# A two-layer mixing and mixture-of-experts block: second token tile of the last shared down half and scatter placed later, output projection waiting block by block, choice matrix by broadcast

**Trace summary.** One profiled execution on the slowest core, in us unless ns is written; L12 is line 12 of the kernel. 1 busy time (PEld: TensorE's weight loads), 2 busy tenths in 40 slices (PEclk: granted clock), 3 DMA queues, 4 the chain that ended last, 5 costly groups with the idle time before them and its releaser, 6 DMA issues.

```text
span 1694.0 us, 22275 instructions
## 1 busy us (share of the span) xinstructions
PE 1636.9 (97%) x8224; PEld 976.1 (58%) x8224; DVE 781.1 (46%) x2039; ACT 395.7 (23%) x955; POOL 108.1 (6%) x169
## 2 busy tenths in 40 slices
PE   3999999999999999999989999999999999999996
PEld 3866888664444444444476778886544444444442
DVE  6465787353433333343254536753433333343334
ACT  1455321021111111111125642101111111111110
POOL 0122110020000000000011211002000000000000
PEclk8999999999999999999999999999999999999998
DMA  9754677389999999999666425754999999999991
GB/s 361 263 205 167 227 261 284 130 327 420 422 421 422 422 421 422 422 422 422 263 215 232 169 100 211 272 202 184 421 421 421 422 422 421 422 423 422 422 421 52
DMA packets 128256, 549.67 MB, mean 324 GB/s; under 512 B 7616, under 2 KB 14528, under 8 KB 79040
## 3 DMA queue, kind: packets, MB, share of 16 engines
q1 hardware_dynamic: 103008, 499.14, 73.2%
q10 hardware_dynamic: 24608, 47.58, 7.8%
q0 software_dynamic: 576, 2.10, 0.3%
HBM read 547.75 MB, written 1.05 MB: 324 GB/s over the span
## 4 chain that ended last, share of the span: by engine, by line
PE 91%; DVE 3%; DMA 3%; issue 1%; ACT 1%; POOL 0%; POOLq 0%; DVEq 0%; ACTq 0%; SPq 0%
PE pb L613 38%; PE pb L980 25%; PE pb L1024 13%; PE pb L1003 7%; DMA experts<-in_ws_down 2%; DMA ring<-in_ada_w 1%; PE pb L760 1%; PE pb L771 1%; PE pb L669 1%; PE pb L902 1%; PE pb L787 1%; PE pb L993 1%; PE pb L991 1%; PE pb L666 1%; DVE acc L1361 0%
## 5 line engine op out<-in xcount | busy, mean ns | idle before, releaser
L980 PE MATMUL pb<-experts,ring 128*64 128x512 f32 x2016 | 451.8, 594 | 0.1
L613 PE MATMUL pb<-uT,ring 128*128 128x256 f32 x1408 | 320.3, 381 | 0.0
L980 PEld LDWEIGHTS pb<-experts,ring 128*64 128x64 f32 x2016 | 144.8, 137 | 286.6 <-issue 258.4
L613 PEld LDWEIGHTS pb<-uT,ring 128*128 128x128 f32 x1408 | 264.9, 190 | 40.2 <-issue 3.2
L1024 PE MATMUL pb<-experts,ring 128*64 128x512 f32 x1008 | 233.8, 598 | 0.9 <-ACT ring L1093 0.9
L1799 DVE TENSOR_TENSOR ring<-ring,pb 128x256 f32<-128x256 f32 x64 | 27.0, 421 | 373.4 <-ACT ring L1221 373.4
L1817 DVE SCALAR_TENSOR_TENSOR y_half<-pb,gate_of,y_half 128x512 fp32r<-128x512 f32 x124 | 93.1, 751 | 173.8 <-ACT y_half L1232 173.8
L613 PEld LDWEIGHTS pb<-choose,u_half 128*128 128x128 f32 x1024 | 126.0, 190 | 51.8 <-issue 51.7
L1232 ACT ACTIVATE y_half<-pb,gate_of 128x512 fp32r<-128x512 f32 x124 | 85.3, 688 | 268.8 <-PE pb L1024 268.8
L1024 PEld LDWEIGHTS pb<-experts,ring 128*64 128x64 f32 x1008 | 67.7, 136 | 128.8 <-issue 127.4
L613 PE MATMUL pb<-choose,u_half 128*128 128x256 f32 x1024 | 138.9, 289 | 2.3 <-DVE choose L1741 2.3
(11 more groups left out here) (184 smaller groups left out, 1324.5 us busy)
## 6 DMA issues: line engine op xcount, KB each, us to landing
experts<-in_w_gate SPq DMA_DIRECT2D x62, 2048.0 KB, 17.4
experts<-in_w_up SPq DMA_DIRECT2D x62, 2048.0 KB, 21.9
experts<-in_w_down SPq DMA_DIRECT2D x62, 2048.0 KB, 19.5
ring<-in_w_in SPq DMA_DIRECT2D x26, 2048.0 KB, 10.4
experts<-in_ada_w ACTq DMA_DIRECT2D x20, 2048.0 KB, 9.4
ring<-in_ada_w SPq DMA_DIRECT2D x8, 1024.0 KB, 13.2
ring<-in_w_br_b SPq DMA_DIRECT2D x4, 1024.0 KB, 7.6
ring<-in_w_br_c SPq DMA_DIRECT2D x4, 1024.0 KB, 13.6
```

The costliest lines, as they stand in the source:

```text
L613: ins = mm(dst, lhs(k), rhs(k), start=(k == 0), stop=(k == n - 1))
L980: ins = mm(pb[64 * e:64 * e + 64, 2, :], xg[:, k % HALF_K, o:o + CAP], expert(l, slot, e, last)[:, 0:2, k * F:(k + 1) * F], start=(k == 0) ...
```

**Old kernel.**

| what | value |
|---|---|
| median of three runs | 1696.32 us |
| the profiled execution's own time | 1696.21 us |
| its span | 1694.0 us |
| TensorE matmul busy | 1636.9 us (97%) |
| VectorE busy | 781.1 us (46%) |
| ScalarE busy | 395.7 us (23%) |
| HBM read | 547.75 MB, 324 GB/s over the span |

**Computes.**

```python
for l in range(DEPTH):
    ...
    y = token_mixing(u, w_in[l], ..., w_out[l])      # ends in merged @ w_out
    x = layer_norm(ALPHA * x + (1 + g1) * y, ln1_g[l], ln1_b[l])
    u = x * (1 + sc2) + sh2
    y = moe_ffn(u, ...)
    x = layer_norm(ALPHA * x + (1 + g2) * y, ln2_g[l], ln2_b[l])

def moe_ffn(...):
    ...
    h = silu(u @ w_gate[e]) * (u @ w_up[e]) * gates[e]
    routed = sum over e of h @ w_down[e]
    shared = (silu(u @ ws_gate) * (u @ ws_up)) @ ws_down
    return routed + shared
```

**Modification.**

`shared_down` and `scatter` take the tiles that they are to do. In the last pair both do tile 0 only; tile 1's part stands in `scatter_last`, behind tile 0's two last matmuls. The last pair's rows are kept in `yacc` instead of `uT`. `mix_out` waits for the merged blocks one at a time in its first product, and for the modulation's read ahead of its last product. The first choice of a layer is made by two instructions over 256 columns instead of eight over 64.

```diff
-        last_rows = uT[:].rearrange("p k n -> p (k n)")[:, 0:D]
+        last_rows = yacc[:, 0, :]
...
             def mix_out(l):
-                pe.wait_ge(merged_done, NGB * (l + 1))
-                pe.wait_ge(mod_read, ada_order.index(own_ada[l][-1]) + 1)
...
-                        contract(pb[:, 4 + 2 * half + t, :], lambda k: mergedT[:, k, t * P:(t + 1) * P],
-                                 lambda k: w[:, k, :], KD).then_inc(y_done, 1)
+                        if half and t:
+                            pe.wait_ge(mod_read, ada_order.index(own_ada[l][-1]) + 1)
+                        for k in range(KD):
+                            if not half and not t:
+                                pe.wait_ge(merged_done, NGB * (l + 1) - KD + k + 1)
+                            ins = mm(pb[:, 4 + 2 * half + t, :], mergedT[:, k, t * P:(t + 1) * P], w[:, k, :],
+                                     start=(k == 0), stop=(k == KD - 1))
+                        ins.then_inc(y_done, 1)
...
-            def shared_down(l, half, begin):
+            def shared_down(l, half, begin, tiles=range(NT)):
...
-                for t in range(NT):
+                for t in tiles:
...
-                if half:
+                if half and t == NT - 1:
                     ins.then_inc(sh_down, 1)
...
-                def scatter(n, parity, begin=False):
+                def scatter(n, parity, begin=False, tiles=range(NT)):
...
-                        for t in range(NT):
+                        for t in tiles:
...
                     for t in range(NT):
+                        if t:
+                            shared_down(l, 1, False, (t,))
+                            scatter(NP - 1, 1 - parity, tiles=(t,))
                         for half in range(2):
...
-                    elif last or before_last:
-                        shared_down(l, int(last), False)
+                    elif before_last:
+                        shared_down(l, 0, False)
+                    elif last:
+                        shared_down(l, 1, False, (0,))
...
-                        scatter(i * 4 + q, (q + 1) % 2, begin=p == 1)
+                        scatter(i * 4 + q, (q + 1) % 2, begin=p == 1, tiles=(0,) if last else range(NT))
...
             def choice(l, e0):
...
+                if isinstance(e0, int) and e0 == 0:
+                    for t in range(NT):
+                        ins = v.tensor_tensor(choose[:, t, :].rearrange("p (e s) -> p e s", e=4),
+                                              slots[:].unsqueeze(1).to_broadcast([P, 4, CAP]),
+                                              places_of[:, t, 0:4].unsqueeze(2).to_broadcast([P, 4, CAP]), ALU.is_equal)
+                else:
```

More of the change, by code:

```diff
@@ L1737, in choice @@
             def choice(l, e0):
[L1739 to L1742, removed]
+                if isinstance(e0, int) and e0 == 0:
[4 more added lines that the diff above has]
+                else:
+                    for t in range(NT):
+                        for e in range(4):
+                            ins = v.tensor_scalar(choose[:, t, CAP * e:CAP * (e + 1)], slots[:], column(place, t, e0 + e), None,
+                                                  ALU.is_equal)
                 ins.then_inc(choose_ready[l], 1)
```

**Forecast.** TensorE was taken to set the order almost everywhere, so its shortened waits count: output projection -2.8 us, choice nothing, experts' tail -5.0 us, together -7.8 us, giving 1688.5 us, range 1686.3 to 1691.2.

**Outcome.** The edit saved 0.65% of the run time.

| | before | after |
|---|---|---|
| median | 1696.2 us (4 runs, 1695.73 to 1697.21) | 1685.18 us (4 runs, 1684.98 to 1686.12) |
| ratio after/before | | 0.9935, 95% interval 0.9923 to 0.9947 |
| the profiled execution's own time | 1696.21 us | 1686.12 us |
| its span | 1694.0 us | 1684.3 us |
| TensorE matmul busy | 1636.9 us | 1635.6 us |

The kernel is 11.0 us faster. The profiled execution of after is the slowest of its four, so that the two traces show 9.7 us of it. TensorE does the same 8224 matmul records in 1.3 us less of busy time; the rest of what went is waiting.

The account below looks back on a forecast made before the run.

Parts of the forecast that it names:

- The output projection: Before it in each layer: waiting per merged block removes 1.4 us and brings the expert loads forward; -2.8 us in sum.
- The tail's moved work: End of each layer's experts: half of shared down and scatter, 1.85 + 1.03 us, moves behind tile 0's last matmuls; -5.0 us.
- waiting for the hidden rows: Last pair's transposes: could start at about 1666.5, but VectorE delivers their rows only at 1666.74; costs 0.2 to 0.4 us.
- Tile 1 was in time: Experts' tail: tile 1's products come about 4.5 us after tile 0's first; VectorE first has six 0.7 us operations.
- The choice in two wide instructions: Start of each expert stage: may save half a microsecond per layer, waited for later at the shared down load; counted as nothing.
- The strongest way to no gain: Tail and projection: tile 1 arrives after VectorE is free, loads do not move; about 1696.5 us; within 0.2% given 0.05.

**Why the prediction was right or wrong.**

Forecast was 1688.5 us (1686.3 to 1691.2) and faster; measured was 1685.18 us, faster, and outside the range, 1.1 us below its lower end. Of the 11.0 us gained, 7.8 were forecast. **The main cause of the outcome is that tile 1's share of shared down and scatter no longer stands ahead of tile 0's last products: the tail part alone took the kernel from 1696.63 to 1689.41 us**, 7.2 us, of which 5.2 are the moved work (2.63 us in layer 0 and 2.59 in layer 1 by the traces). The output projection, which now waits for the merged blocks one at a time, is the second, 3.8 us when changed alone.

- *The tail's moved work (tile 1's shared down and scatter), forecast 5.0 us.* The mechanism and the sum were right, 5.2 us; the working behind the sum was off twice, and the two errors cancel. The time from the start of shared down half 0 to the last products fell from 25.82 to 23.19 us in layer 0 and from 25.79 to 23.20 in layer 1. Forecast was half of the records' durations, 1.85 + 1.03 us, less 0.2 to 0.4 us of waiting for the hidden rows. From start to start the four records of shared down saved 1.72 us (3.54 to 1.82 in layer 1) and the four of scatter 0.89 (2.00 to 1.11), 0.27 less than the halves. The wait did not come: VectorE ended the hidden rows at 1659.70 and the transposes started at 1659.93, 1.82 us after shared down, when tile 0's four records of it alone take about that. Tile 1 was in time, as forecast: it was complete about 2.7 us before VectorE wanted it.
- *What the shorter wait between the layers does to TensorE's clock, not in the forecast at all.* This is the step that failed: the sum took the tail at 5.0 us, 2.5 in each layer, and put what TensorE does behind the shortened wait at nothing. Measured alone, the tail was worth 7.2 us. With the tail changed in layer 1 alone the kernel took 2.5 us less, with both 7.2 us less, so layer 0's is worth 4.7, 2.1 more than its 2.6 us of moved work. Before, TensorE waited 3.89 us for the norm of the first tile, and came out of it at a granted clock of 0.50 (1.2 GHz); with the tail changed alone it waited 1.25 us and the clock stayed at 1.00 (2.4 GHz). The stretch from layer 0's last products to the rotation product early in layer 1 took 26.2 us then, against 27.8, 28.0, 28.2, 29.0 and 29.2 us in the five traces with the full wait of 3.89 us (mean 28.4): 2.2 us, which is what was missing. It all lies behind the transposes' start: up to there it is 7.59 us in each of these traces, though with the tail moved eight more records stand in it. The two runs' difference of 4.7 us agrees in size, if not sharply: their intervals are over 3 us wide, and 3.6 us for each layer is inside them. That the clock was up behind the short wait and down behind the long one is what the traces show side by side; that the length of the wait decides it is argued. With the long wait filled with 14 products that nobody reads, and nothing else changed, TensorE got a new idle time of 4.15 us and the kernel lost 3.7 us, so that run leaves the causal step unproven. The Trainium skill, "TensorE: Matmul & The Clock Gate", section "The HAM clock gate", says that the array is gated to 1.2 GHz once idle and released by activity; the traces agree, with 1.97 us for eight transposes after the long wait and 1.09 after the short one.
- *The same in the complete change.* Its traced execution kept the clock only through the transposes (1.09 us) and lost it for the next 32 records (3.28 us, granted 0.58), behind waits of 1.25 and 1.73 us that were the same with the tail alone. So the stretch took 27.4 us, 1.0 below the mean of 28.4 and not 2.2: the short wait did not keep the clock up in each execution. The other three executions were 0.8 to 1.1 us faster; that they kept the clock longer would explain it, but it was not traced. Their mean granted clock over the whole span was 0.994, 0.997 and 0.997 against 0.993, which agrees but doesn't say where: from 30 to 40 us, too, it was 0.61 in the kernel before and 1.00 in another trace.
- *The output projection, forecast 2.8 us.* The mechanism was right and the size too small by 0.5 us in the traces and 1.0 by the medians. The wait of 1.39 us went, and with it 0.15 us between the product before it and its first (start to start 3.46 instead of 5.00 us), and another 0.1 us in the first product: 1.65 us in layer 0, 1.66 in layer 1, 3.3 in the traces. That this would move the expert loads and so be kept to the stage's end was right: changed alone, it led by 2.32 us before the experts of layer 0 and by 2.28 near their end (0.73 us of both from the start of the execution).
- *The choice in two wide instructions, counted as nothing.* That the gain is waited for later was right as far as the traces go: 0.39 us gained at the first gather of layer 0 was lost again by the shared down (a step of -0.45 us). The place was another than forecast: the wait for the shared down load stayed at 0.5 us, and with the choice changed alone TensorE's weight loads waited for the experts' up weights 28 times instead of 23 in layer 0, with the lead falling between 514 and 708 us. Changed alone it took 1695.8 us against 1696.63, with no effect inside the interval, so a few tenths of a microsecond may be left over.
- *The start of the execution.* Of the 9.7 us between the two traces 0.86 were there at the first matmul, which nothing changed reaches. With only the last pair's rows put in `yacc`, it started 0.95 us earlier too, and the median was 1696.54 us. It belongs to the traces, not to the medians' 11.0.
- *The strongest way to no gain*, tile 1 arriving too late and the load stream staying where it was, did not happen: neither part of it.

Added up: 5.2 (moved work) + 3.3 (projection) + about 2.1 (clock, from the run with the tail alone) = 10.6 of the 11.0 us. In the complete change's own trace only about half of the 2.1 is seen, and where its other executions won the rest is open. The parts run alone add to 7.2 + 3.8 + 0.8 = 11.8, the same within their intervals.

**What to carry to other kernels.**

Work that only the second tile's consumer needs belongs behind the first tile's last product, if the consumer is busy for longer than the work takes: here 2.6 us a layer, unwaited for. When a change shortens a wait of TensorE (here from 3.9 us to 1.25), look at the granted clock on the far side, and price the instructions there at both levels; the shorter wait may pay twice, if not in every execution. And where loads saturate the DMA queue (here at a DMA share of 1.02), a gain at the head of the stage counts if it also releases the loads earlier: the projection's 2.3 us stayed to the stage's end, the choice's 0.4 us did not.

**What the runs showed of the hardware.**

- The same records took longer behind a long idle time of TensorE than behind a short one: after 3.89 us without a matmul record, 1.97 us for eight transposes (1.59 in one of five traces) and 3.3 to 3.7 us for the 32 records behind them, at 0.50 to 0.57 granted (0.64 in the 1.59 us); after 1.25 us, 1.09 us for the transposes at 1.00, and for the 32 records, another 1.73 us of idle time later, 1.97 us at 1.00 in one trace and 3.28 at 0.58 in another. How long the lower level lasts varies from execution to execution of kernels that are the same there: the 16 records behind them took 2.05 us in two traces of the kernels with the long wait, 2.44 to 3.06 in three others.
- 28 extra matmul records ahead of the jump out of a branch were followed by 4.15 us in which TensorE did nothing, although its input was there 0.7 us into them.
- The first matmul of the kernel starts anywhere from 13.16 to 14.26 us after the span's start. Two single traces should be lined up behind that point before their spans are compared.
